# A hybrid streaming layer on 8 cores: load order at the start, reciprocal square roots as exp(-ln/2), and new orders on every engine

## The diff under test

The two loads of own tokens stand next to each other, the first strip of weights is loaded in two halves with a semaphore each, and the loads of the first pairs, the chunks, the gates' weights and the residual stand in another order. All four reciprocal square roots (own tokens, stream, layer norm, output norm) were a square root on ScalarE and a reciprocal on VectorE (in the stream's case in the reverse order); they are now Ln and then Exp with scale -0.5, both on ScalarE, with tables loaded ahead of them. Eight warm-up matmuls stand before the first item instead of five. The orders of TensorE, ScalarE, VectorE and GpSimd are new; the operations are otherwise the same. (Only the parts of the orders that are spoken of are shown.)

```diff
             def load_first_strip(h):
-                sp.dma_start(ring[:, 0, h], w_pairs[0, :, h]).then_inc(first_strip if h == 0 else ring_loaded[0], 16)
+                if h == 0:
+                    for q in range(2):
+                        half = slice(HALF * q, HALF * (q + 1))
+                        sp.dma_start(ring[:, 0, 0, half], w_pairs[0, :, 0, half]).then_inc(first_strip[q], 16)
+                else:
+                    sp.dma_start(ring[:, 0, 1], w_pairs[0, :, 1]).then_inc(ring_loaded[0], 16)
...
             load_own(0)
+            load_own(1)
             load_par()
-            load_own(1)
+            load_first_strip(0)
+            load_first_strip(1)
             load_lam()
-            load_first_strip(0)
+            load_pair(1)
             load_first_chunk(0)
             load_first_chunk(1)
-            load_first_strip(1)
-            load_pair(1)
+            load_pair(2)
+            load_pair(3)
             load_first_weights(0)
             load_chunk(1)
-            load_pair(2)
             load_chunk(2)
-            load_pair(3)
-            load_first_weights(1)
             load_pair(4)
             load_gates()
+            load_keep()
+            load_first_weights(1)
...
# TensorE
-            warm_up(5)
+            warm_up(8)
             in_item(("g", 0))
             in_item(("v", 0))
             in_item(("g", 1))
             in_item(("v", 1))
+            in_item(("g", 2))
+            in_item(("v", 2))
+            in_item(("g", 3))
+            in_item(("v", 3))
             chunk_sum(0)
             x_chunk(0, 0)
-            in_item(("g", 2))
-            in_item(("v", 2))
             x_part(0, 1, 0)
-            in_item(("g", 3))
+            in_item(("g", 4))
+            x_part(0, 1, 1)
             chunk_sum(1)
-            x_part(0, 1, 1)
+            chunk_sum(2)
             x_chunk(0, 2)
-            chunk_sum(2)
-            in_item(("v", 3))
-            in_item(("g", 4))
             in_item(("v", 4))
+            in_item(("gr", 0))
             x_chunk(1, 0)
...
             wor_item(0)
             wor_item(1)
-            wor_item(2)
-            in_item(("gc", 6))
             ln_early_means()
             ln_means()
+            in_item(("gc", 6))
+            in_item(("gc", 7))
+            ln_variances()
+            wor_item(2)
             wor_item(3)
-            in_item(("gc", 7))
             wor_item(4)
-            ln_variances()
+            wor_item(5)
             gate_chunk(7, 0)
-            wor_item(5)
             wor_item(6)
...
# ScalarE
-            def rs_sqrt():
-                act.wait_ge(rs_inverse, NCH)
-                A(rs[:, :], rs[:, :], ACT.Sqrt).then_inc(rs_root, 1)
+            def rs_scale():
+                for i in range(NCH):
+                    act.wait_ge(chunk_summed, i + 1)
+                    A(rs[:, cols(i)], ps[:, RS_BANK[i], 0:CH], ACT.Ln).then_inc(rs_log, 1)
+                act.wait_ge(rs_log, NCH)
+                A(rs[:, :], rs[:, :], ACT.Exp, scale=-0.5).then_inc(rs_done, 1)
...
-            def own_sqrt():
+            def own_scale():
                 act.wait_ge(own_sum, 2)
-                A(rs_own[:, :], ps[:, SUM_BANK, 0:VW], ACT.Sqrt, bias=eps[:, :]).then_inc(own_root, 1)
+                A(rs_own[:, :], ps[:, SUM_BANK, 0:VW], ACT.Ln, bias=eps[:, :]).then_inc(own_log, 1)
+                act.wait_ge(own_log, 1)
+                A(rs_own[:, :], rs_own[:, :], ACT.Exp, scale=-0.5).then_inc(own_rs, 1)
...
# VectorE (ln_inverted and out_inverted go in the same way)
-            def rs_inverted(i):
-                dve.wait_ge(chunk_summed, i + 1)
-                dve.reciprocal(rs[:, cols(i)], ps[:, RS_BANK[i], 0:CH]).then_inc(rs_inverse, 1)
...
-            def own_inverted():
-                dve.wait_ge(own_root, 1)
-                dve.reciprocal(rs_own[:, :], rs_own[:, :]).then_inc(own_rs, 1)
```

More of the change, by code:

```diff
@@ L195, in build @@
         ring_loaded = [sem(f"ring_loaded{i}") for i in range(N_RING)]
-        first_strip = sem("first_strip")
+        first_strip = [sem(f"first_strip{q}") for q in range(2)]
         xw_first, xw_loaded = sem("xw_first"), sem("xw_loaded")
@@ L353, in own_product @@
                 p = PAIR_NUMBER[pair]
-                if item == IN_ITEMS[0]:
-                    pe.wait_ge(first_strip, 16)
-                else:
+                if item != IN_ITEMS[0]:
                     pe.wait_ge(ring_loaded[p % N_RING], 16 * (p // N_RING + 1))
@@ L536, in _ @@
             gate_chunk(1, 0)
-            in_item(("g", 5))
+            in_item(("v", 5))
             gate_chunk(1, 1)
-            in_item(("v", 5))
+            x_chunk(3, 0)
             gate_chunk(1, 2)
-            x_chunk(3, 0)
             x_chunk(3, 1)
             x_chunk(3, 2)
+            in_item(("gr", 2))
             gate_chunk(2, 0)
-            in_item(("gr", 2))
+            x_chunk(4, 0)
+            gate_chunk(2, 1)
             in_item(("gr", 3))
-            gate_chunk(2, 1)
-            x_chunk(4, 0)
+            x_part(4, 1, 0)
             gate_chunk(2, 2)
-            x_chunk(4, 1)
+            x_part(4, 1, 1)
             x_chunk(4, 2)
@@ L775, in _ @@
+            act.preload_act_table_set("natural_log_exp_and_others")
             own_squares(0)
             own_squares(1)
-            own_sqrt()
+            own_scale()
             act.preload_act_table(ACT.Exp)
-            chunk_high(0, range(0, 4))
+            softplus_exp()
             in_item(("g", 0))
-            chunk_high(0, range(4, 8))
             in_item(("v", 0))
+            conv_first(0)
+            chunk_high(0, range(0, 6))
+            in_item(("g", 1))
+            in_item(("v", 1))
@@ L783, in _ @@
+            conv_first(1)
+            in_item(("g", 2))
+            chunk_high(0, range(6, 8))
             weight_high(0)
-            in_item(("g", 1))
-            softplus_exp()
-            chunk_high(1, range(0, 2))
+            in_item(("v", 2))
+            in_item(("g", 3))
+            chunk_high(1, range(0, 3))
             squares(1, 0)
             squares(1, 1)
[L789 to L792, removed]
@@ L806, in _ @@
-            act.preload_act_table(ACT.Sqrt)
-            rs_sqrt()
-            act.preload_act_table(ACT.Exp)
+            chunk_high(2, range(0, 4))
+            conv_first(2)
+            chunk_high(2, range(4, 6))
+            in_item(("v", 3))
+            in_item(("g", 4))
+            chunk_high(2, range(6, 8))
+            act.preload_act_table_set("natural_log_exp_and_others")
+            rs_scale()
+            act.preload_act_table(ACT.Exp)
+            weight_high(1)
             tap(0)
@@ L810, in _ @@
             weight_high(2)
-            in_item(("g", 4))
             in_item(("v", 4))
             gate_tanh(0, 0)
-            weight_high(3)
[L815 to L819, removed]
+            in_item(("gr", 0))
+            gate_tanh(0, 1)
+            conv_first(3)
+            tap(1)
+            in_item(("gr", 1))
+            weight_high(3)
             gate_tanh(0, 2)
-            in_item(("gr", 1))
@@ L828, in _ @@
             gate_tanh(1, 0)
+            tap(2)
+            in_item(("g", 5))
+            in_item(("v", 5))
             gate_tanh(1, 1)
-            tap(2)
+            weight_high(4)
             gate_tanh(1, 2)
-            weight_high(4)
             decay_tanh(1)
-            in_item(("g", 5))
             decay_exp(1)
-            in_item(("v", 5))
             decay_square(1)
@@ L840, in _ @@
             act.preload_act_table(ACT.Exp)
-            weight_high(5)
+            in_item(("gr", 2))
             gate_tanh(2, 0)
             conv_first(4)
+            conv_first(5)
+            weight_high(5)
             tap(3)
-            in_item(("gr", 2))
+            gate_tanh(2, 1)
             in_item(("gr", 3))
-            gate_tanh(2, 1)
             gate_tanh(2, 2)
@@ L854, in _ @@
             act.preload_act_table(ACT.Exp)
-            gate_tanh(3, 0)
+            weight_high(6)
+            in_item(("g", 6))
             tap(4)
-            in_item(("g", 6))
-            conv_first(5)
+            gate_tanh(3, 1)
             in_item(("v", 6))
-            gate_tanh(3, 1)
-            weight_high(6)
+            in_item(("g", 7))
             gate_tanh(3, 2)
@@ L868, in _ @@
             act.preload_act_table(ACT.Exp)
-            weight_high(7)
[L870 to L875, removed]
+            gate_tanh(4, 0)
+            tap(5)
+            in_item(("v", 7))
+            in_item(("gr", 4))
+            conv_first(6)
+            gate_tanh(4, 1)
+            weight_high(7)
             gate_tanh(4, 2)
-            in_item(("gr", 4))
             decay_tanh(4)
@@ L907, in _ @@
             decay_exp(6)
+            decay_square(6)
+            in_item(("gc", 4))
             in_item(("gc", 5))
-            tap(7)
-            decay_square(6)
+            ln_square(0)
+            ln_square(1)
             act.preload_act_table(ACT.Sqrt)
```

(291 more changed lines are left out.)

168 lines of the change are left out of this document (57 added, 111 removed).

## What the kernel has to compute

```python
def hybrid_layer(x, ...):                      # prompt (16 meta + 1024 tokens) and sample (32 tokens)
    xn = rms_norm(x, pre_g)
    u = jnp.einsum('btd,de->bte', xn, w_in)    # 1024 -> 5 * 1024
    xr, gr, cv_v, cv_g, gc = jnp.split(u, [D_RG, 2*D_RG, 2*D_RG+D_CV, 2*D_RG+2*D_CV], axis=-1)
    xr, rg_buf_new = causal_dwconv(xr, rg_buf, rg_cw, rg_cb)       # width 4
    hr, rg_h_new = rg_lru(xr, rg_h, rg_wa, rg_ba, rg_wx, rg_bx, rg_lam)   # gates, then h = a h + b
    y_r = hr * jax.nn.silu(gr)
    v = cv_v * jax.nn.sigmoid(cv_g)
    v, cv_buf_new = causal_dwconv(v, cv_buf, cv_cw, cv_cb)         # width 31
    v = jax.nn.silu(layer_norm(v, cv_lg, cv_lb))
    y_c = (jnp.einsum('btc,ce->bte', v, cv_w2) + cv_b2) * jax.nn.silu(gc)
    y = jnp.einsum('btm,md->btd', jnp.concatenate([y_r, y_c], axis=-1), w_out)
    return x + rms_norm(y, post_g), rg_buf_new, rg_h_new, cv_buf_new
```

## Baseline

| | before |
|---|---|
| time, median of 3 runs | 264.68 us (262.4 to 264.93) |
| profiled execution: its time | 264.23 us |
| its span on the slowest core (others) | 262.3 us (256.8 to 262.3) |
| TensorE matmuls busy | 244.2 us, 93% of the span |
| VectorE busy | 222.4 us, 85% |
| ScalarE busy | 176.4 us, 67% |
| granted TensorE clock, mean of the core | 0.981 |
| granted clock from 11.3 to 25.0 us | 0.88 |
| bytes read from HBM | 39.92 MB, 155 GB/s over the span |

### Its profile

How to read it: one execution, slowest core, us unless ns; L and a number is a source line. 1 busy time by engine, 2 the same in 40 slices (tenths; PEclk the granted TensorE clock), 3 DMA queues, 4 the chain that set the end, 5 groups by cost and what they waited for, 6 DMA issues and landing times.

```text
span 262.3 us, 4539 instructions; the slowest of 8 cores (256.8 to 262.3 us)
## 1 busy us (share of the span) xinstructions
PE 244.2 (93%) x1730; PEld 231.5 (88%) x1730; DVE 222.4 (85%) x465; ACT 176.4 (67%) x282; POOL 26.2 (10%) x48
## 2 busy tenths in 40 slices
PE   8659998999999999999999999999999869999990
PEld 8559997999999899999999999999999868999980
DVE  1798599999999999999999999999999995690025
ACT  2542795160999799969977789786979993920240
POOL 0000000000004022002114002004102100110000
PEclk9979999999999999999999999999999988999997
DMA  7999999468044000009730022440153199789502
GB/s 166 325 279 320 334 330 260 159 210 270 3 174 149 1 0 2 0 2 271 242 130 0 1 71 91 160 162 0 37 207 120 35 250 335 244 292 282 236 0 85
DMA packets 11508, 40.89 MB, mean 156 GB/s; under 512 B 3168, under 2 KB 5344, under 8 KB 7904
## 3 DMA queue, kind: packets, MB, share of 16 engines
q1 hardware_dynamic: 11488, 40.62, 48.4%
HBM read 39.92 MB, written 0.70 MB: 155 GB/s over the span
## 4 chain that ended last, share of the span: by engine, by line
PE 73%; DMA 11%; DVE 9%; ACT 3%; SPq 2%; issue 1%; DVEq 0%; ACTq 0%
PE ps L363 33%; PE ps L386 11%; PE ps L387 10%; PE ps L388 10%; DMA raw<-x_stream 8%; PE ps L412 7%; DMA ring<-w_pairs 3%; DVE conv L1095 3%; DVE xl L1067 2%; DVE rg_x L1131 1%; PE ps L422 1%; ACT sq L652 1%; DVE rs L1058 1%; PE ps L482 1%; PE ps L480 1%
## 5 line engine op out<-in xcount | busy, mean ns | idle before, releaser
L363 PE MATMUL ps<-xn,ring 128*128 128x136 f32 (+1 forms) x512 | 72.6, 298 | 4.1 <-DMA ring<-w_pairs 2.9
L363 PEld LDWEIGHTS ps<-xn,ring 128*128 128x128 f32 x512 | 68.8, 192 | 7.2 <-issue 3.4
L1095 DVE SCALAR_TENSOR_TENSOR conv<-vin,par,conv 128x136 f32<-128x136 f32 x240 | 70.2, 353 | 0.0
L386 PE MATMUL ps<-xh,wh 128*128 128x348 f32 x192 | 63.9, 333 | 0.0
L387 PE MATMUL ps<-xl,wh 128*128 128x348 f32 x192 | 61.7, 321 | 0.0
L388 PE MATMUL ps<-xh,wl 128*128 128x348 f32 x192 | 61.5, 320 | 0.0
L386 PEld LDWEIGHTS ps<-xh,wh 128*128 128x128 f32 x192 | 36.0, 188 | 2.4 <-issue 2.0
L701 ACT ACTIVATE ra<-ps,derived 64x348 f32<-64x348 f32 x48 | 26.1, 544 | 16.7 <-PE ps L412 15.9
L387 PEld LDWEIGHTS ps<-xl,wh 128*128 128x128 f32 x192 | 36.1, 188 | 0.2
L388 PEld LDWEIGHTS ps<-xh,wl 128*128 128x128 f32 x192 | 36.1, 188 | 0.0
L1131 DVE SCALAR_TENSOR_TENSOR rg_x<-rg_in,par,rg_x 128x1044 f32<-128x1044 f32 x24 | 31.2, 1298 | 0.0
(11 more groups left out here) (122 smaller groups left out, 315.2 us busy)
## 6 DMA issues: line engine op xcount, KB each, us to landing
ring<-w_pairs SPq DMA_DIRECT2D x23, 1024.0 KB, 9.4
xw<-w_x SPq DMA_DIRECT2D x3, 1024.0 KB, 7.1
ring<-w_pairs SPq DMA_DIRECT2D x4, 768.0 KB, 5.5
raw<-x_stream SPq DMA_DIRECT2D x2, 1392.0 KB, 23.2
ring<-w_pairs SPq DMA_DIRECT2D x3, 512.0 KB, 7.3
raw<-x_stream SPq DMA_DIRECT2D x2, 696.0 KB, 9.4
xw<-w_x SPq DMA_DIRECT2D x2, 512.0 KB, 22.0
own<-x_own SPq DMA_DIRECT2D x2, 332.0 KB, 4.2
```

Of the source, the lines that this page charges most:

```text
L363: mm = pe.matmul(out, ring[:, p % N_RING, h, k], rhs(k), start=start and k == 0, stop=stop and k == KT - 1, skip_group_check=shared)
L386: pe.matmul(out, wh[:, b, k], xh[:, i, k], start=k == 0, stop=False)
L1095: STT(out=conv[:, t], in0=vin[:, t, k:k + W], scalar=par[:, t, P_CW + k:P_CW + k + 1], in1=conv[:, t], op0=ALU.mult, op1=ALU.add).then_inc ...
```

## On the chip

The edit saved 0.67% of the run time.

| | before | after |
|---|---|---|
| median, 16 runs each | 264.69 us | 262.81 us |
| ratio to the kernel before | 1 | 0.9933 (95% interval 0.9905 to 0.9961) |
| profiled execution: its time | 264.23 us | 262.61 us |
| spans of the eight cores: lowest, mean, highest | 256.8, 259.1, 262.3 us | 254.8, 257.7, 260.1 us |
| VectorE busy, slowest core | 222.4 us | 213.1 us |

The change is 0.7% faster, about 1.8 us of 264.7; 6.8 us were forecast. The slowest core is core 5 before and core 4 after.

What follows compares the result with a forecast made beforehand. TensorE was taken to bound the kernel, VectorE almost as full, so time is won only where TensorE waits: 4 (head) + 2.2 (late weights wait) + 0.6 (tail) = 6.8 us, giving 258.0 us, range 254.5 to 262.5.

Steps and rivals of the forecast that it cites:

- The wait of 2.21 us before the last gates goes: Late in the kernel: TensorE's wait for weights vanishes because items freeing the buffer come before more output products; 2.2 us.
- The head gives 4 of 6.1 us: Kernel start: earlier first item, no strip wait and faster matmuls total 6.1 us; 4 us kept, as token chunk 1 lands later.
- Its first term: Head, before the first item: own-token halves loaded together give 1.5 us, an exponential replacing a reciprocal 0.7 us; 2.2 forecast.
- the wait for weights of 2.88 us: Head, behind the first item: TensorE's wait for a strip should end with strips loaded ahead of the chunks; 2.88 us.
- the 1.0 us of slow matmuls: Head, behind the strip wait: matmuls at 0.182 us each against 0.161 should speed up with strips ahead of chunks; 1.0 us.
- The tail gives 0.6 us: Behind the last product: a reciprocal over 136 columns, estimated at 1.0 us, becomes about 0.4 us; 0.6 us won.
- The way to a slower kernel: Chunks land 6 us later, first eviction slips from 54.08 to about 59, recurrent groups follow: 267 us; slower was given 0.06.

## Looking back

### Why the prediction was wrong

The prediction was 258.0 us (254.5 to 262.5), with 4 us from the head, 2.2 from a wait for weights that was to go, and 0.6 from the tail. The kernel took 262.81 us, ratio 0.9933 (0.9905 to 0.9961): the direction was right, the size was not.

**The main cause: the residual's load, moved up in the load queue, held back the weights behind it.** That load waits for the last stream product; in the changed kernel it is issued at 183.28 us, and the weights of the first output items stand two places behind it in the order of the loads. Up to there the loads moved 36 GB/s where they had moved 93 (core 4, 150 to 184 us), then 222 where they had moved 132. TensorE waited 1.6 to 2.6 us for these weights on five of eight cores. With the residual's load alone put back, no core waited there and the ratio was 0.9793 (0.9724 to 0.9862), so the line took 1.4%, about 3.7 us (0.4 to 2.4% by the ends of the two intervals); put alone into the kernel before, it cost 0.9% (ratio 1.0093, 1.0049 to 1.0137). The page "DMA: Bandwidth & Descriptors" of the Trainium skill (section "Anatomy of one DMA — SWDGE (gpsimd) path") notes that any semaphore wait of a DMA happens on the issuing sequencer before dispatch. The traces agree, for loads issued by SyncE: in the changed kernel SyncE issued weights at 145 and 162 us and then none until 183.88 us, right behind the residual's load.

The steps, one by one:

- *The wait of 2.21 us before the last gates goes.* It did: no core of the changed kernel waits there, where four had waited 1.2 to 2.2 us. The step failed in what it left out. It read the new order of the items and not the new order of the loads, and so missed a wait of 2.62 us 17 us earlier on the slowest core, after which 24 matmuls took 4.69 us instead of 3.05, as 24 had taken 4.72 behind the old wait. One wait had been traded for another. Two effects made the trade costly: the time is that of the slowest core, and the wait hits some cores and not others (spans from 254.8 to 260.1 us in the changed kernel, 255.8 to 257.4 with the residual's load put back).
- *The head gives 4 of 6.1 us.* Its first term was right in size: the first item starts 2.0 us earlier on average, against 2.2 forecast. The terms behind it were not: the wait for weights of 2.88 us and the 1.0 us of slow matmuls were to end. The changed kernel waits 2.8 to 4.0 us ahead of the fifth item instead, on all eight cores, and half of them then run the next 64 matmuls in 10.95 us instead of 9.28. By the last stream product 0.9 us was left on average (1.85 between the slowest cores), and 0.2 us in the kernel with the residual's load put back, whose head is the same. So this term, 4 us, is mis-sized more than any other.
- *Why the head's wait did not go.* The prediction took the waits for a matter of which load comes first. In the kernel before, with only the own-token loads put together and two roots made exponentials, the earlier start was eaten: on the slowest cores the wait for the second strip grew from 2.88 to 4.79 us. In the changed kernel, with pair 2 loaded ahead of token chunk 0, TensorE waited 3.7 to 6.0 us until ScalarE, behind its work on chunk 0, had read an earlier item out of PSUM; with that read moved up too (and the residual's load put back), it waited 2.8 to 4.1 us two items later, for the next such read. What all these orders share is that the DMA engines are full: from 10 to 34 us their share is 0.97 to 1.00 on every core of both kernels, and 0.98 and 0.99 on the slowest cores of the orders just told. So a load that is moved up makes another one late: behind chunk 0 it was pair 2 that TensorE waited for, and with pair 2 ahead of it the work on chunk 0 started 4 to 6 us later (17.62 and 19.87 us became 21.64 and 25.79 on core 3). That is an argument from these shares: no run took bytes out of the head, and whether another order would free it stays open.
- *The tail gives 0.6 us* by an exponential in place of a reciprocal. In the chain of waits the reciprocal of 1.01 us became an exponential of 0.33, so 0.7 us. Right.
- *The way to a slower kernel.* It said that the chunks land 6 us late, the first eviction slips to about 59 us, and the time becomes 267 us. Its premise came true, chunk 1 landed 5.4 us later on the slowest core, and its consequence did not: the first eviction moved from 54.08 to 52.70 us (53.25 to 52.77 on average). The scale that it needs had been made by reciprocals on VectorE, the last two 4.51 us, and a root that ended at 54.0 us; as an exponential on ScalarE it was ready at 50.1. VectorE, rid of 9.3 us of work in all, did 38 convolution steps ahead of the eviction instead of 7.
- *Not forecast:* on cores without a wait for weights, the stretch from the last stream product to the sums of squares fell from 66.5 to 65.45 us. Four waits of 0.4, 0.8, 0.56 and 0.20 us (the first `w2` item, a gate, the variances of the layer norm) became two of 0.3 us.

With the residual's load put back, the kernel is 2.1% faster than before (about 5.5 us of 264.7). That this is close to the 6.8 that were summed is luck, as the sum is another: on average the head gave 0.2 us, the stretch from the last stream product to the sums of squares 1.6 (67.2 to 65.6), and what follows 0.7. The rest is that the slowest core gained more than the mean (spans from 262.3 to 257.4 us, their mean from 259.1 to 256.6).

### What to carry to other kernels

When loads are reordered, go through the queue and ask of each load that waits for compute what stands behind it: a load not needed until the end, put ahead of weights, took back about 3.7 of the 5.5 us that the rest of the change brought. A start that is pulled forward is worth only what the next arrival of data allows; follow the next three waits before the gain is counted, and look whether the DMA engines are full there, as they were here up to 34 us. Where the time is that of the slowest core, read a wait on all cores before it is priced: one that strikes only some of them counts in full when the slowest is among them.

### What the runs showed of the hardware

Two waits of the same length can end with TensorE at either clock. At the first output items of the changed kernel core 4 waited 2.62 us and ran 24 matmuls in 4.69 us (its timeline row at 197.11 us), with a granted clock of 0.91 from 184 to 202 us. Core 3 of the same execution, its timeline of TensorE and its row for that stretch (stretch, its length, busy us of PE, PEld, DVE, ACT and POOL, granted clock, DMA share, GB/s):

```profile
197.25 3.02 PE L369 MATMUL ps<-sgr,ring 128*128 128x136 f32 x24 [2.57 <-DMA ring<-w_pairs]
```

```profile
184.00:202.00 18.00, 15.43 (x133) 14.78 (x130) 14.40 (x42) 13.07 (x25) 1.58 (x7) 1.00 0.68 222
```

It had idled as long, 2.57 us, kept a granted clock of 1.00, and ran the same 24 matmuls in 3.02 us. The page "TensorE: Matmul & The Clock Gate" of the Trainium skill (section "What's actually happening") has the clock at one of two levels, 1.2 or 2.4 GHz, and never between. The traces agree: from 198 to 201 us the granted clock is 0.50 on core 4, the lower level, and 1.00 on core 3. The length of the wait alone did not decide it: core 0 waited 1.96 us only, and its 24 matmuls took 4.69 us too. So a wait costs its length here, or its length and 4.69 - 3.02 = 1.67 us more.

Table loads of ScalarE stand back to back at 1.28 us each in the chain of waits of the kernel after, with next to nothing between them (start us, us, what):

```profile
207.21 1.28 ACT L927
208.49 0.01 issue
208.50 1.28 ACT L928
```

The first loads the table for exponentials, which the second replaces at once; it was not tried what leaving it out would give.
